# First adaLN of a hybrid decoder layer: the order of squares and evictions, and the place of one x tile

**Profiler page.** One profiled execution on the slowest core, in us unless ns is written; L12 is line 12 of the kernel. 1 busy time (PEld: TensorE's weight loads), 2 busy tenths in 40 slices (PEclk: granted clock), 3 DMA queues, 4 the chain that ended last, 5 costly groups with the idle time before them and its releaser, 6 DMA issues.

```text
span 3341.4 us, 65006 instructions; the slowest of 8 cores (3322.0 to 3341.4 us)
## 1 busy us (share of the span) xinstructions
PE 2902.2 (87%) x20879; PEld 1696.8 (51%) x20879; DVE 1715.2 (51%) x2605; ACT 1253.9 (38%) x2336; POOL 1298.2 (39%) x1569
## 2 busy tenths in 40 slices
PE   0276899999999999998888788558899999999998
PEld 0255545555555555544455454434466666665444
DVE  5555744444444444421655656544477777772115
ACT  0255144443444444444445546434422222220013
POOL 0243545665555655562123414321132222234333
PEclk9988989999999999965999899769999999999999
DMA  9953313232332322231111111643354444436754
GB/s 310 299 148 114 93 54 92 77 97 69 90 85 83 91 69 75 69 96 37 39 42 50 48 39 39 196 160 152 115 201 152 152 152 152 152 133 201 224 167 158
DMA packets 174626, 398.36 MB, mean 119 GB/s; under 512 B 17264, under 2 KB 120544, under 8 KB 154080
## 3 DMA queue, kind: packets, MB, share of 16 engines
q1 hardware_dynamic: 143056, 331.15, 30.9%
q10 hardware_dynamic: 31248, 63.06, 6.4%
HBM read 367.89 MB, written 26.25 MB: 118 GB/s over the span
## 4 chain that ended last, share of the span: by engine, by line
PE 76%; DMA 7%; DVE 6%; ACT 5%; issue 4%; POOL 1%; DVEq 0%; ACTq 0%; SPq 0%; POOLq 0%
PE ps L1915 18%; PE ps L2025 9%; PE ps L726 7%; PE ps L737 6%; PE ps L796 6%; PE ps L1274 6%; PE ps L781 6%; PE ps L1810 4%; PE ps L780 4%; PE ps L746 3%; DMA wstg<-w_u 2%; PE ps L715 2%; PE ps L697 1%; DMA ymix<-yo 1%; DVE cv L1480 1%
## 5 line engine op out<-in xcount | busy, mean ns | idle before, releaser
L1915 PE MATMUL ps<-h2T,wu 128*128 128x342 bf16 x4224 | 614.5, 308 | 1.8 <-DVEq L156 1.8
L864 ACT ACTIVATE PT<-ps,sm 128x384 bf16<-128x384 f32 (+2 forms) x696 | 392.5, 569 | 493.6 <-PE ps L781 395.7
L1915 PEld LDWEIGHTS ps<-h2T,wu 128*128 128x128 bf16 x4224 | 409.3, 97 | 207.0 <-issue 2.1
L937 DVE TENSOR_REDUCE bmax<-ps 128x2 f32<-128x512 f32 x456 | 307.6, 688 | 291.8 <-PE ps L746 288.5
L671 POOL TENSOR_TENSOR bacc<-bacc,bst 128x256 f32<-128x256 f32 x512 | 377.3, 737 | 75.2 <-POOL bst L669 2.6
L669 POOL TENSOR_TENSOR bst<-bst,sc_silu 128x256 f32<-128x256 f32 x512 | 323.8, 633 | 95.4 <-DMA bst<-w_ada 95.2
L1868 POOL CAST wu<-wu 128x2048 bf16<-128x2048 f32 x88 | 167.5, 1904 | 471.4 <-PE ps L1915 414.3
L1274 PE MATMUL ps<-hT,wU 128*128 128x512 bf16 (+1 forms) x1376 | 324.8, 392 | 8.5 <-DVE dts L1442 5.9
L2025 PE MATMUL ps<-wd,aT 128*128 128x512 bf16 x1408 | 304.2, 379 | 0.0
L1480 DVE SCALAR_TENSOR_TENSOR cv<-ubuf,sm,cv 128x512 f32<-128x512 f32 (+1 forms) x258 | 208.0, 806 | 186.1 <-ACT cv L1393 147.7
L1885 ACT ACTIVATE ub<-ps 128x342 f32<-128x342 f32 x264 | 120.6, 457 | 453.6 <-PE ps L1915 453.6
(11 more groups left out here) (244 smaller groups left out, 3602.0 us busy)
## 6 DMA issues: line engine op xcount, KB each, us to landing
wu<-w_up SPq DMA_DIRECT2D x88, 1024.0 KB, 4.9
bst<-w_ada SPq DMA_DIRECT2D x512, 128.0 KB, 2.1
wd<-w_down SPq DMA_DIRECT2D x88, 512.0 KB, 4.7
wstg<-w_u ACTq DMA_DIRECT2D x48, 512.0 KB, 4.1
hTf<-xl SPq DMA_DIRECT2D x22, 1024.0 KB, 13.9
stgS<-w_u SPq DMA_DIRECT2D x36, 512.0 KB, 4.1
wA<-w_ada ACTq DMA_DIRECT2D x16, 1024.0 KB, 17.5
wA<-w_ada SPq DMA_DIRECT2D x16, 1024.0 KB, 19.3
```

The lines of the kernel that those rows point to most:

```text
L864: act.activation(out=PT[n % 3][:, lo:hi], in_=score_ps(("S", h, ci, kt))[:, lo:hi], func=AF.Exp, bias=rb31[:, h:h + 1]).then_inc(hd_a.sem, ...
L937: dve.tensor_reduce(out=bmax[:, b0 + 2 * tc:b0 + 2 * tc + 2], in_=ps[:, :].rearrange("p (b t) -> p b t", b=2), axis=AX.X, op=ALU.max).then ...
L1915: mm = pe.matmul(ps[:, 0:UPW], wv[:, kc, :], h2Tv[:, kc, UP0 + part * UPW:UP0 + (part + 1) * UPW], start=(kc == 0), stop=(kc == 15))
```

**Timings so far.**

| | us |
|---|---|
| time, median of 3 runs | 3343.11 (3339.36 to 3651.77) |
| the profiled execution's own time | 3342.97 |
| its span, slowest core (core 3) | 3341.4 |
| spans of the 8 cores | 3322.0 to 3341.4 |
| TensorE busy in the span | 2902.2 (87%) |
| ScalarE busy | 1253.9 (38%) |
| VectorE busy | 1715.2 (51%) |
| GpSimd busy | 1298.2 (39%) |
| stretch of the transposes, from 150.80 to 346.00 | 195.20 |
| in it TensorE / ScalarE / VectorE / GpSimd busy | 140.50 / 114.50 / 108.90 / 76.06 |
| in it the mean granted TensorE clock | 0.85 of full speed |

**Task.**

```python
def reference(x, c, w_ada, b_ada, norm_mix_g, w_in, ...):
    mod = silu(c) @ w_ada + b_ada
    shift_m, scale_m, gate_m, shift_f, scale_f, gate_f = split(mod, 6)
    h = rms_norm(x, norm_mix_g) * (1.0 + scale_m) + shift_m      # the first adaLN, the part that is changed
    q, k, v, xs, z, bmat, cmat, dt_raw = split(h @ w_in)
    attn = rms_norm(moba_attention(q, k, v, rel_bias))
    ssm = ssd_mixer(xs, z, bmat, cmat, dt_raw, ...)
    x = x + gate_m * (concat([attn, ssm]) @ w_out)
    h = rms_norm(x, norm_ffn_g) * (1.0 + scale_f) + shift_f
    x = x + gate_f * conv_ffn(h, w_up, ..., w_down)
    return rms_norm(x, final_norm_g)
```

**Modification.** The statistics of the next group are no longer spread as one tile after each four chunks: tiles 0 and 1 both come after the first four chunks, tile 2 after the second four, tile 3 after the third four, and none after the last four. For group 7, only tile 0 comes within group 6, and tiles 1 to 3 after it (before: tiles 0 and 1 within, 2 and 3 after). The place of tile 27 (fourth of group 6) was (0, 0), last held by group 5; it is now (0, 1), last held by group 4. The four tiles of group 7 move one place along: tile 28 had a place last held by group 4 and now one of group 5; tile 29 had one of group 5 and now one of group 6; tiles 30 and 31 had and have places of group 6.

```diff
@@ -307,7 +307,9 @@
     X_PLACE = [(4, 1), (3, 1), (2, 1), (0, 1), ("O", 0), (1, 1), (5, 1), (6, 1), ("O", 1), ("O", 2), (3, 0), (2, 0), (3, 1), (1, 0), (0, 0), (4, 1),
-               ("O", 0), (1, 1), (0, 1), (2, 0), ("O", 1), (2, 1), (1, 0), (0, 0), (1, 1), ("O", 0), ("O", 2), (0, 0), (0, 1), ("O", 1), ("O", 0), ("O", 2)]
+               ("O", 0), (1, 1), (0, 1), (2, 0), ("O", 1), (2, 1), (1, 0), (0, 0), (1, 1), ("O", 0), ("O", 2), (0, 1), ("O", 1), ("O", 0), ("O", 2), (0, 1)]
+
+    STATS_AT = [(0, 1), (2,), (3,), ()]
@@ -404,8 +406,9 @@
                 if s < NG:
                     for kc in range(4 * i, 4 * i + 4):
                         yield ("NT", s, kc)
-                if s + 1 < NG and (s + 1 < NG - 1 or i < 2):
-                    yield ("NX", s + 1, i)
+                for j in STATS_AT[i]:
+                    if s + 1 < NG and (s + 1 < NG - 1 or j < 1):
+                        yield ("NX", s + 1, j)
                 if s >= 1 and s != NG - 1:
                     for part in (0, 1):
                         yield ("KV"[i // 2], 0, tc, i % 2 * 2 + part)
@@ -413,7 +416,7 @@
                     yield pend.pop(0)
             if s == NG - 2:
 
-                for i in (2, 3):
+                for i in range(1, 4):
                     yield ("NX", NG - 1, i)
```

**Estimate beforehand.** In the 195 us of transposes no engine was taken as full: TensorE waits for VectorE's fourth-tile multiplication, last in a chain. 7 + 7 - 3 = 11 us off gave 3332 us, within 3312 to 3346.

**Outcome.** Run time stayed within half a per cent, up by 0.45%.

The changed kernel takes 3368.07 us as the median of 20 runs (3346.09 to 3707.27), beside 3339.67 us (20 runs, 3332.92 to 3702.74) for the kernel before on the same chips. These medians hold executions in which one die (four of the eight cores) ran slower, and all ratios and times from here on are of the others alone. The ratio is 1.0045, with a 95% interval of 1.0028 to 1.0063, which is about 15 us (0.0045 x 3340); the medians are 3350.3 and 3338.5 us, 12 us apart. So the change made the kernel 12 to 15 us slower. The forecast was 3332 us, 11 us under the 3343 us that was known of the kernel before.

What follows compares the result with a forecast made beforehand.

Steps and rivals of the forecast that it cites:

- the third tile ready 1 to 1.5 us sooner: Transposes: earlier squares let VectorE's third-tile multiplication end 1 to 1.5 us sooner, the fourth too; 7 us over five groups.
- The double squares as the rival: Transposes: late loads landing one after another and double squares starve banks, 3 us a group, 3355 us; no separate chance given.
- a part of TensorE's idle time would only move to the middle of a group: Transposes: two squares in a row delay ScalarE's next evictions, moving part of TensorE's wait mid-group; no size given.
- "7 us gained" by tile 27's place: End of group 5: tile 27's load comes a group earlier, cutting TensorE's 11.46 us wait; 7 us gained.
- "4 us or so": End of group 5: the level TensorE's 11.46 us wait should fall to, as left to the other groups.
- "About 3 us" for the three late loads: After group 6: three tiles loaded instead of two, with a third square of 1.9 us, lengthen TensorE's wait by about 3 us.

**Why the prediction was wrong.**

**The main cause.** The changed kernel takes 1.0045 of the time before (1.0028 to 1.0063), because it puts VectorE's multiplication of the third x tile in front of evictions that TensorE still needs, at a time when GpSimd holds VectorE up. In the changed kernel that multiplication takes 5.67 us in four of the eight groups (1.29 us alone) and ends 1.08 us after GpSimd's second tile; TensorE waits 31.8 us for VectorE's evictions, which it didn't before, and groups 1 to 4 of the transposes take 106.0 us where they took 97.3 us (core 3; 8.7 to 11.1 us more on the four cores of its die). With the change kept and VectorE's multiplications alone moved behind its evictions, the kernel took 0.9977 of the time before (0.9966 to 0.9987) and those waits were 3.2 us. With the change kept and GpSimd's instructions alone cut in two, nothing left out, the multiplication took 1.56 us, the groups 86.9 us, and the kernel 0.9976 (0.9931 to 1.0021).

**The step that failed: the third tile ready 1 to 1.5 us sooner, the fourth with it, and so 1.5 us gained in each of five groups, 7 us.** Groups 1 to 4 lost 8.7 us instead (core 3). That the third tile gains little was nearly right. Counted from the first eviction of group 1, the third tile ended at 17.3 us before and at 16.5 us after, the fourth at 20.8 and 20.6 us. What was wrong was to take a group to be as long as the way to its fourth tile. Before, TensorE had transposed all sixteen chunks when VectorE stood, and the standing cost only the wait at the group's end. Now VectorE stands with three chunks and part of the projection to come, and TensorE does those after it: its next group started 3.25 us after the fourth tile was ready, where before it was 0.25 us. About 1.5 us of that is the low clock after the wait: the last quarter of the projection took 3.47 us at a granted TensorE clock of 0.50, the 1.2 GHz level, where the quarter before it took 1.95 us at 1.00. The prediction had the number for the hold, 3.53 us beside 1.29 us, and used it only to say how little the tile gains, not to ask who waits behind VectorE meanwhile.

**The double squares as the rival.** The prediction's way to a slower kernel was two squares in a row that starve the transposes of banks, 3355 us. That the time came out near it (3350 us) was luck, for the mechanism wasn't it: with the two squares still together and those of the third and fourth tile back at their places the kernel took 0.9998 of the time before (0.9986 to 1.0011). The remark that a part of TensorE's idle time would only move to the middle of a group was right, but it named ScalarE's evictions (12 us more waiting, which was still there in the variant with the multiplications moved, where the loss was gone), not VectorE's (31.8 us), and no term of the sum stood for it.

**"7 us gained" by tile 27's place.** Right in kind, and in size on core 3 only: with the squares spread evenly and the new places kept, group 5 took 22.8 us where it took 29.5 us there and 26.3 to 29.5 us over the eight cores. TensorE's wait fell from 11.46 to 5.44 us; the "4 us or so" to which it should fall was too low, since the starts of groups 1, 2, 4 and 5 waited 9.44, 6.02, 6.74 and 5.32 us before. In the changed kernel itself core 3 gained 2.8 us in group 5.

**"About 3 us" for the three late loads.** Too small: in the kernel with the squares spread evenly and the new places kept, TensorE's wait in the tail was 14.22 us where it was 9.0 us, and group 6 took 42.4 us where it took 36.6 us. The third load's square starts 13.8 us after the issue, where the second and last one of before started 8.8 us after it. The gain of the place and this loss cancel: 0.9997 (0.9985 to 1.0009). In the changed kernel the tail's wait grew by 3.7 us, of which up to 1.9 us are once more VectorE held by GpSimd (4.02 us for a multiplication of 1.29 us).

**What stays open.** The transposes account for 7 to 12 us on the four cores of the first die, and the measured loss is 12 to 15 us. The profiled execution, of 3380.17 us, is the longest of those compared (the others took 3346.09 to 3355.98 us) and lifts the ratio. On its second die the transposes took 15 to 19 us more, at a granted clock of 0.71 to 0.80; whether the change has a part in that wasn't tried. The variants with the multiplications moved and with GpSimd's instructions cut had a granted clock of 0.90 in the transposes where the kernel before had 0.85; how much of their gain that is isn't separated either.

**What to carry to other kernels.**

Moving an instruction earlier on an in-order engine is a gain only if it can proceed then; if another engine's instruction holds it, it holds in turn all that stands behind it. Look up how long the same instruction takes beside that engine and alone, and place it behind the work that others wait for, or make the holder's instructions shorter. And a load that is brought forward by taking a place from later loads has to be priced at the place where those end up.

**What the runs showed of the hardware.**

VectorE's multiplication of a 128x2048 f32 tile in SBUF takes 1.28 to 1.29 us alone. Begun while GpSimd multiplied a tile of the same size, it ended 1.08 us after that GpSimd instruction in all 304 cases on the eight cores of five kernels, though it was begun between 0.2 and 4.6 us ahead of that end. GpSimd's instruction took 5.44 us all the same; it took 6.39 us where it began 0.55 us after VectorE's. The Trainium skill, in "SBUF — State Buffer", section "SBUF: two separate sides", says that GpSimd and a VectorE instruction in a 2-port mode (or with two SBUF inputs) take a pair of ports as an exclusive lock for a whole instruction: the one that starts first has it, and the other fully blocks. For these tiles the trace agrees with that; no row says in which mode the multiplication ran.

With GpSimd instructions of 1024 columns (half a tile, 2.84 us alone) it is only partly so. Begun 0.6 to 1.6 us after GpSimd's start (96 cases in the kernel with GpSimd's second tile halved and the one with all its tiles cut in two), VectorE's multiplication wasn't held to GpSimd's end: it took 1.28 to 1.58 us, and GpSimd gave way, its instruction being stretched to between 3.08 and 3.76 us. Begun 1.8 us or more after GpSimd's start, it was held as beside a whole tile and ended at least 1.08 us after GpSimd; there it got through only where GpSimd's instruction had itself begun during a multiplication of VectorE's (16 cases). At the same 0.84 us after GpSimd's start the multiplication took 5.67 us beside a whole tile and 1.34 us beside a half. Here the measurement decides; why the size makes this difference is not known from these runs. Cutting GpSimd's tiles in two cost it 11.54 us where it took 10.86 us a group; it gave VectorE back 4.1 us on the third tile, and the fourth took 2.03 us for 1.28 us.
